# Two-layer hybrid decoder trunk: layers written out, stage ends and LayerNorms token tile by token tile, X transposed on the chip, a new order of the mixer's chunks

## The chip, the cores and the metric

The kernel runs on one core of a Trainium2 chip. The core has five engines that run their own instruction streams and meet at semaphores: TensorE (matmuls, called PE), VectorE (DVE), ScalarE (ACT), GpSimd (POOL) and SyncE (SP), which here only issues DMAs. The metric is the device time of one execution in microseconds; lower is better.

## What is computed

Two layers over 256 tokens of width 1024, everything float32. Each layer:

```
proj = x @ w_in                                  # 17408 columns: 3 groups of q,k,v; ret q,k,v,g; two gates
attn = softmax-weighted sum over 3 groups of dilated causal window attention (8 heads of 128)
ret  = silu(ret_g) * group_norm(retention(rotary(ret_q), rotary(ret_k), ret_v))      (4 heads, values of 512)
mix  = (sigmoid(gate_a) * (attn @ w_attn_proj) + sigmoid(gate_r) * (ret @ w_ret_proj)) @ w_out
x    = layer_norm(ALPHA * x + mix)
ple  = sigmoid(x @ w_ple_gate) * (p @ w_ple_proj)
h    = causal_conv3(x @ w_up) + conv_b;  gate, up = split(h)
x    = layer_norm(ALPHA * x + (gelu(gate) * up) @ w_down + ple)
```

## The kernel before

Tokens lie in two tiles of 128. The weights stream through as 123 chunks a layer, each 1024 x 256 (or 256 x 1024) floats, 1 MB, in a ring of three slots. A chunk goes through a fixed pipe: SP loads it into `raw` (`load`, L226), ACT makes the high half `w_hi` (`to_hi`, L299), DVE subtracts for the low half `w_lo` (`to_lo`, L527), and TensorE takes it in three matmuls for each block (`split_product`: hi*hi, hi*lo, lo*hi, so 48 matmuls of 256 columns for a chunk). `to_hi` of chunk c waits until TensorE has finished chunk c-3, whose slot it takes. Two or three chunks of each layer get their low half on POOL instead (L869).

One pass of the mixer loop (four passes a layer, `Fori` over j inside a `Fori` over the layers) takes 15 chunks. `transposed` products put features on partitions (q, k, gates), `by_token` products put tokens there (values). The pass interleaves softmax attention with the chunks: `scores(0)` after chunk 7, DVE's `mask_and_max` and ACT's `exp`, DVE's `normalise`, `transpose_prob` (after chunks 10 and 13), ACT's copies of the transposed probabilities, and `attend`. The rotary halves of chunks 7 and 8 are DVE's `rotate`; the retention scores follow chunk 10.

After the passes come the projections and `w_out` (24 chunks, `from_mid` accumulates 24 matmuls of 512 columns for each `w_out` chunk into four banks `acc`), the first norm, the position term `ple` (2 chunks of 12 matmuls of 512 columns, 4 gate chunks), and 11 turns of two up chunks and one down chunk. A norm is `layer_norm_start` on DVE (L542 sum with the residual X, L545 statistics), the power -1/2 on POOL (L874), `normalised` on DVE (L560), eight transposes on TensorE (L984), the scale and shift in the transposed layout on DVE (L587, first half) and ACT (L319, second half) into `xT_f` in SBUF, its high half on ACT (L326) and its low half on DVE (`x_low`, L579). X itself is updated by POOL (tile 0, L880, L882) and DVE (tile 1), scaled by ALPHA on POOL, and `ple` is added on POOL (L902 to L906). TensorE runs matmuls on zeros (`keep_clock`, L962) in the norms. Both tiles are normed before the next chunk starts:

```
layer_norm_start(n2, c0)
x_transposed(n2, 0, 0)
normalised(n2, 1)
x_low(n2 + 1, 0)
x_transposed(n2, 0, 1)
x_low(n2 + 1, 1)
```

The listing follows.

Of the kernel before, what the change touches and what calls it, by code (L numbers as in the profile page):

```python
# [15 lines left out]
F32 = mybir.dt.float32  # L16
# [47 lines left out]
USES = (20 + 4 + 2 + NF, 20 + 4 + 2 + NF, 20 + 4 + 2, 4 + 4 + 2)  # L64
U_MERGE = (20, 20, 20, 4)
U_PLE = (24, 24, 24, 8)
U_MLP = (26, 26, 26, 10)
# [24 lines left out]
def program(nc, x, xT, positions, w_in, w_attn_proj, w_ret_proj, w_out, w_up, w_down,  # L92
            w_ple_gate, ple_operands, ln_rows, feature_params, constants, out):
    ctx = ExitStack()
    with ctx:
# [13 lines left out]
        attn_hi = sb("attn_hi", [P, HEADS, SEQ], F32R)  # L109
        attn_lo = sb("attn_lo", [P, HEADS, SEQ], F32R)  # L110
# [3 lines left out]
        mid_hi = sb("mid_hi", [P, 2, 2, SEQ], F32R)  # L114
        mid_lo = sb("mid_lo", [P, 2, 2, SEQ], F32R)
        const = sb("const", [P, NCC])
        feat = sb("feat", [P, NPC])
# [3 lines left out]
        decayed_hi = sb("decayed_hi", [P, 384], F32R)  # L121
        decayed_lo = sb("decayed_lo", [P, 384], F32R)
        zero_r = sb("zero_r", [P, 512], F32R)
        scratch = sb("scratch", [P, 13568])

        def view(start, shape):
# [9 lines left out]
        rv_hi = mid_hi[:, :, :, :].rearrange("p s k t -> p (s k t)").rearrange("p (t n) -> p t n", t=TT)  # L136
        rv_lo = mid_lo[:, :, :, :].rearrange("p s k t -> p (s k t)").rearrange("p (t n) -> p t n", t=TT)

        qk = view(0, (6, 2, SEQ))
        att_v = view(3072, (NG, TT, CH))  # L140
        prob = view(4608, (1152,))
        probT = view(5760, (2, NG, 384))
        roped = view(8064, (2, 2, SEQ))
        rope_c = view(9088, (2, SEQ))
        rope_s = view(9600, (2, SEQ))
        decayed = view(11136, (384,))
        ret_y = view(11520, (TT, RV))
        ret_t = view(9088, (4, SEQ))
        silu = view(12544, (4, SEQ))
# [3 lines left out]
        xT_f = view(4096, (KT, SEQ))  # L153
        ple = view(6144, (TT, D))
        sig = view(8192, (2, 512))
        prod_r = view(9216, (512,))
        prod_a = view(9728, (512,))
        mid = view(10240, (2, SEQ))
        hpad = view(10752, (4, 258))
        conv = view(11784, (4, SEQ))  # L160
        ple_sig = view(12808, (512,))
# [23 lines left out]
        raw_loaded = [sem(f"raw_loaded{s}") for s in range(RING)]  # L185
        hi_ready = sem("hi_ready")
# [3 lines left out]
        const_in, angle_in, x_in, feat_in, rows_in, stored = (sem(n) for n in (  # L190
            "const_in", "angle_in", "x_in", "feat_in", "rows_in", "stored"))
        xT_in = [sem(f"xT_in{t}") for t in range(TT)]
# [24 lines left out]
        x_scaled, residual_ready = sem("x_scaled"), sem("residual_ready")  # L217
# [4 lines left out]


        @block.sync
        def _(sp):
            def load(c0, c, src, width=CE):  # L226
                s = c % RING
# [4 lines left out]
                sp.wait_ge(lo_ready, c0 + c + 1)  # L232
                sp.dma_start(dst, src).then_inc(raw_loaded[s], 16)

            def part(w, l, k0, nk, n0, n):

                v = w.rearrange("l (k p) n -> l p k n", p=P)
                return v[bass.ds(l, 1), :, bass.ds(k0, nk), bass.ds(n0, n)].rearrange("l p k n -> (l p) k n")

            sp.dma_start(const[:, CC_ID:NCC], constants[:, CC_ID:NCC]).then_inc(angle_in, 16)  # L240
            sp.dma_start(xT_f[:, :, 0:P], xT.rearrange("(k p) t -> p k t", p=P)[:, :, 0:P]).then_inc(xT_in[0], 16)
            with sp.Fori(0, DEPTH) as l:
                with sp.Fori(0, NJ) as j:
                    c0 = sp.snap(l * C_LAYER + j * C_MIX)
                    load(c0, 0, part(w_in, l, 0, KT, j * RV + RV0, CH))
                    for c in range(6):
                        load(c0, 1 + c, part(w_in, l, 0, KT, j * CH + (3 * (c // 2) + c % 2) * D, CH))
                    load(c0, 7, part(w_in, l, 0, KT, j * CH + RQ0, CH))
                    load(c0, 8, part(w_in, l, 0, KT, j * CH + RK0, CH))
                    load(c0, 9, part(w_in, l, 0, KT, j * RV + RV0 + CH, CH))  # L250
                    for g in range(NG):
                        load(c0, 10 + g, part(w_in, l, 0, KT, j * CH + (3 * g + 2) * D, CH))
                    for u in range(2):
                        load(c0, 13 + u, part(w_in, l, 0, KT, j * RV + RG0 + u * CH, CH))
                c0 = sp.snap(l * C_LAYER + C_MERGE)
                load(c0, 0, part(w_in, l, 0, KT, GA0, CH))
                load(c0, 1, part(w_in, l, 0, KT, GR0, CH))
                load(c0, 2, part(w_ret_proj, l, 0, KT, 0, CH))
                load(c0, 3, part(w_ret_proj, l, KT, KT, 0, CH))
                load(c0, 4, part(w_attn_proj, l, 0, KT, 0, CH))  # L260
                with sp.Fori(0, NJ - 2) as j:
                    c0 = sp.snap(l * C_LAYER + C_MERGE + j * 6)
                    load(c0, 5, part(w_in, l, 0, KT, j * CH + GA0 + CH, CH))
                    load(c0, 6, part(w_out, l, j * 2, 2, 0, D))
                    load(c0, 7, part(w_in, l, 0, KT, j * CH + GR0 + CH, CH))
                    load(c0, 8, part(w_ret_proj, l, 0, KT, j * CH + CH, CH))
                    load(c0, 9, part(w_ret_proj, l, KT, KT, j * CH + CH, CH))
                    load(c0, 10, part(w_attn_proj, l, 0, KT, j * CH + CH, CH))
                c0 = sp.snap(l * C_LAYER + C_PLE)
                load(c0, -7, part(w_in, l, 0, KT, GA0 + (NJ - 1) * CH, CH))  # L270
                load(c0, -6, part(w_in, l, 0, KT, GR0 + (NJ - 1) * CH, CH))
                load(c0, -5, part(w_ret_proj, l, 0, KT, (NJ - 1) * CH, CH))
                load(c0, -4, part(w_ret_proj, l, KT, KT, (NJ - 1) * CH, CH))
                load(c0, -3, part(w_attn_proj, l, 0, KT, (NJ - 1) * CH, CH))
                load(c0, -2, part(w_out, l, 2 * NJ - 4, 2, 0, D))
                load(c0, -1, part(w_out, l, 2 * NJ - 2, 2, 0, D))
                for u in range(2):
                    load(c0, u, ple_operands[bass.ds(l, 1), u, :, :].rearrange("l p n -> (l p) n"), CE_PLE)
                for j in range(NJ):
                    load(c0, 2 + j, part(w_ple_gate, l, 0, KT, j * CH, CH))  # L280
                c0 = sp.snap(l * C_LAYER + C_MLP)
                load(c0, 0, part(w_up, l, 0, KT, 0, CH))
# [15 lines left out]
        def _(act):  # L298
# [32 lines left out]
            for t in range(TT):  # L331
# [7 lines left out]
                if t == 0:  # L339
                    to_hi(0, 0, 0)  # L340
# [7 lines left out]
            with act.Fori(0, DEPTH) as l:  # L348
# [5 lines left out]
                with act.Fori(0, NJ) as j:  # L354
# [18 lines left out]
                    for c in range(C_MIX):  # L373
# [13 lines left out]
                        if c == 8:  # L387
                            exp(0)
# [824 lines left out]
```

## Time and profile before

| what | value |
|---|---|
| runs of the kernel | 1587.81, 1589.49, 1591.19 us (median 1589.49) |
| profiled execution, first to last instruction | 1586.6 us |
| what the median has beside this span | 2.9 us |
| TensorE busy | 1543.5 us (97%) |
| DVE, ACT, POOL busy | 947.0, 753.7, 81.3 us |
| mean DMA rate | 168 GB/s |

The rows below come from one profiled execution, which is known by its span. In a timeline, a row gives start, length, engine, line of the listing, operation, output and inputs, and in brackets how long the engine had been idle and what it waited for; rows merged into one carry a count. Matmuls overlap, so the distance between starts is the cost of one. [...]

### The profile page before, as it was taken

The page shows a single profiled execution, that of the slowest core. Times are in us where ns is not written, and L with a number is a line of the kernel's source. Part 1 is how long each engine was busy: PE and PEld are TensorE (multiplying, and loading weights), DVE is VectorE, ACT ScalarE, POOL GpSimd, SP SyncE. Part 2 cuts the span into 40 slices and gives each one's busy share as a digit, 9 for nine tenths or more (in the row PEclk, how much of TensorE's full clock was granted, in tenths as well). Part 3 has the DMA queues.
Part 4 walks back from the last instruction along what each step waited for, and adds up shares of the span by engine and source line. Part 5 has one row for each costly group of instructions (what it writes and reads, how often), then busy time and mean ns, then how long its engine had stood idle before and what let it go on. Part 6 is the DMA issues. An engine that isn't in the chain of part 4 may idle for free.

```text
span 1586.6 us, 28993 instructions
## 1 busy us (share of the span) xinstructions
PE 1543.5 (97%) x11795; PEld 1494.1 (94%) x11795; DVE 947.0 (60%) x1013; ACT 753.7 (48%) x806; POOL 81.3 (5%) x45
## 2 busy tenths in 40 slices
PE   7999999999999999999989999999999999899995
PEld 7999999999999989999789999999999999899995
DVE  5644655546544587666756456455464545876666
ACT  5445354454533356555444544544444334465652
POOL 0000000000000041000210000000000001400001
PEclk9999999999999999999989999999999999999998
DMA  9545544444455546556445364453545555555550
GB/s 301 180 135 175 167 134 160 157 159 160 155 190 184 173 159 213 172 185 198 133 151 174 106 210 135 157 177 114 187 157 172 181 178 173 184 184 185 188 185 27
DMA packets 233205, 266.35 MB, mean 168 GB/s; under 512 B 4160, under 2 KB 223808, under 8 KB 232640
## 3 DMA queue, kind: packets, MB, share of 16 engines
q1 hardware_dynamic: 230688, 258.56, 49.4%
q10 hardware_dynamic: 2464, 7.06, 1.2%
q8 instruction: 36, 0.59, 0.2%
q14 instruction: 17, 0.14, 0.0%
HBM read 264.55 MB, written 1.05 MB: 167 GB/s over the span
## 4 chain that ended last, share of the span: by engine, by line
PE 81%; issue 14%; DVE 3%; ACT 1%; DMA 1%; POOL 0%; SPq 0%; DVEq 0%; ACTq 0%; POOLq 0%
PE bank L923 23%; PE bank L924 23%; PE bank L925 23%; PE acc L923 2%; PE acc L924 2%; PE acc L925 2%; PE acc L1020 1%; PE acc L1006 1%; PE acc L1015 1%; DVE xT_lo L579 1%; PE acc L1003 1%; PE acc L1022 1%; DMA raw<-w_in 1%; PE acc L1070 0%; PE acc L1042 0%
## 5 line engine op out<-in xcount | busy, mean ns | idle before, releaser
L527 DVE TENSOR_TENSOR w_lo<-raw,w_hi 128x2048 fp32r<-128x2048 f32 x240 | 559.7, 2333 | 411.7 <-ACT w_hi L304 411.0
L923 PE MATMUL bank<-xT_hi,w_hi 128*128 128x256 f32 x2240 | 636.9, 284 | 0.0
L925 PE MATMUL bank<-xT_hi,w_lo 128*128 128x256 f32 x2240 | 634.5, 283 | 0.0
L924 PE MATMUL bank<-xT_lo,w_hi 128*128 128x256 f32 x2240 | 634.4, 283 | 0.0
L304 ACT ACTIVATE w_hi<-raw 128x2048 fp32r<-128x2048 f32 x246 | 469.4, 1910 | 166.7 <-PE bank L925 94.3
L923 PEld LDWEIGHTS bank<-xT_hi,w_hi 128*128 128x128 f32 x2240 | 430.0, 192 | 1.9 <-DVE w_lo L527 0.4
L924 PEld LDWEIGHTS bank<-xT_lo,w_hi 128*128 128x128 f32 x2240 | 430.1, 192 | 1.5
L925 PEld LDWEIGHTS bank<-xT_hi,w_lo 128*128 128x128 f32 x2240 | 430.1, 192 | 0.0
L923 PE MATMUL bank<-w_hi,xT_hi 128*128 128x256 f32 x768 | 222.5, 290 | 7.3 <-DVE xT_lo L579 6.5
L312 ACT ACTIVATE scratch<-bank 128x512 f32<-128x512 f32 x112 | 67.0, 598 | 332.6 <-PE bank L925 332.5
L924 PE MATMUL bank<-w_lo,xT_hi 128*128 128x256 f32 x768 | 218.8, 285 | 0.0
L925 PE MATMUL bank<-w_hi,xT_lo 128*128 128x256 f32 x768 | 218.5, 285 | 0.0
L923 PEld LDWEIGHTS bank<-w_hi,xT_hi 128*128 128x128 f32 x768 | 148.7, 194 | 10.8 <-DVE xT_lo L579 8.7
L924 PEld LDWEIGHTS bank<-w_lo,xT_hi 128*128 128x128 f32 x768 | 148.8, 194 | 0.2
L925 PEld LDWEIGHTS bank<-w_hi,xT_lo 128*128 128x128 f32 x768 | 148.7, 194 | 0.0
L813 DVE SCALAR_TENSOR_TENSOR scratch<-scratch,feat 128x256 f32<-128x256 f32 x176 | 77.6, 482 | 66.5 <-ACT scratch L484 60.6
L923 PE MATMUL acc<-w_hi,mid_hi 128*128 128x512 f32 x240 | 94.0, 392 | 0.9 <-DVE mid_lo L532 0.9
L924 PE MATMUL acc<-w_lo,mid_hi 128*128 128x512 f32 x240 | 93.8, 391 | 0.0
L925 PE MATMUL acc<-w_hi,mid_lo 128*128 128x512 f32 x240 | 93.5, 389 | 0.0
L925 PE MATMUL bank<-ret_hi,w_lo 128*128 128x256 f32 x256 | 72.5, 283 | 0.0
L924 PE MATMUL bank<-ret_lo,w_hi 128*128 128x256 f32 x256 | 72.5, 283 | 0.0
L923 PE MATMUL bank<-ret_hi,w_hi 128*128 128x256 f32 x256 | 72.5, 283 | 0.0
(156 smaller groups left out, 1478.6 us busy)
## 6 DMA issues: line engine op xcount, KB each, us to landing
raw<-w_in SPq DMA_DIRECT2D x136, 1024.0 KB, 5.0
raw<-w_up SPq DMA_DIRECT2D x44, 1024.0 KB, 5.1
raw<-w_down SPq DMA_DIRECT2D x22, 1024.0 KB, 4.8
raw<-w_ret_proj SPq DMA_DIRECT2D x16, 1024.0 KB, 5.0
raw<-w_attn_proj SPq DMA_DIRECT2D x8, 1024.0 KB, 4.9
raw<-w_out SPq DMA_DIRECT2D x8, 1024.0 KB, 5.1
raw<-w_ple_gate SPq DMA_DIRECT2D x8, 1024.0 KB, 4.9
scratch<-ln_rows ACTq DMA_DIRECT2D x4, 1024.0 KB, 5.6
```

Source lines behind the costliest of these rows:

```text
L304: nc.scalar.activation(w_hi[:, s, :], raw[:, s, :], ACT.Copy).then_inc(hi_ready, 1)
L312: nc.scalar.activation(dst, src, func, scale=scale).then_inc(bank_read[b], 1)
L527: nc.vector.tensor_tensor(w_lo[:, s, :], raw[:, s, :], w_hi[:, s, :].bitcast(F32), ALU.subtract).then_inc(lo_ready, 1)
L579: nc.vector.tensor_tensor(xT_lo[v], xT_f[v], xT_hi[v].bitcast(F32), ALU.subtract)\
L813: ins = nc.vector.scalar_tensor_tensor(out=conv[:, 2 * half + b, :], in0=hpad[:, 2 * half + b, tap:tap + SEQ], scalar=feat[:, bass.ds(i * ...
L923: mm(dst, st_hi, mv_hi, start=start, stop=False)
L924: mm(dst, st_hi, mv_lo, start=False, stop=False)
L925: return mm(dst, st_lo, mv_hi, start=False, stop=stop)
L1003: mm(acc[0][:, g * P:(g + 1) * P], qk[:, 2 * g, a, 0:P], qk[:, 2 * g + 1, a, 0:P], start=True, stop=True)
L1006: ins = mm(acc[1 + g // 2][:, (g % 2) * SEQ:(g % 2 + 1) * SEQ], qk[:, 2 * g, a, P:SEQ], qk[:, 2 * g + 1, a, :], start=True, stop=True)
L1015: ins = nc.tensor.transpose(acc[g][:, o * P:(o + 1) * P], prob[:, src:src + P], ident)
L1020: mm(acc[a][:, 0:SEQ], att_v[:, g, 0, a * P:(a + 1) * P], probT[:, a, g, 0:SEQ], start=(g == 0), stop=False)
```

## The change

The loop over the layers is written out, and so is the first pass of the mixer loop in each layer; the other loops stay. What moves:

- Start: the input xT is no longer read. SP loads X in two tiles, and TensorE transposes them into `acc`; ACT copies the high halves and DVE subtracts the low halves straight from there. The first chunk is loaded and split in two halves. The constants and both layers' parameters are loaded by SP between early chunks.
- Mixer: the chunks come as rv0, rv1, v of group 0, three pairs q and k, ret q, ret k, v of groups 1 and 2, two ret_g. `scores(0)` follows chunk 9, the retention scores and `transpose_prob(0)` chunk 11, `transpose_prob(1)` chunk 14. `attend(0)` writes `bank[1]`.
- Stage ends: `last_mids` adds the last chunks for tile 0 first, then for tile 1. For the feed-forward part three down chunks are kept for it, the up chunks of the last two turns come before, and the last chunk gets a slot of its own in the buffer of `attn`.
- Norms: each tile is summed, normed, transposed, scaled in place in `acc` and split there; the next stage's first two or three chunks run their first half (`token_half`) as soon as tile 0 is ready. `keep_clock` stays only at the start. ALPHA*X is folded into DVE operations; the position term is added by DVE in the first feed-forward turn; POOL updates both tiles of X after the low halves. In the last norm DVE alone writes X, in two fused operations, and tile 0 is stored first.

```
+        def w_slot(l, c):
+            return RING if c == LAST else (c + 2 * l) % RING
+        def freed(l, c):
+            return c if l and c < RING else c + 1
 # SP
+            x_tile(0)
+            sp.dma_start(raw[:, 0, 0:CE // 2]..., part(w_in, 0, 0, 4, RV0, CH)).then_inc(first_loaded, 16)
+            sp.dma_start(raw[:, 0, CE // 2:CE]..., part(w_in, 0, 4, 4, RV0, CH)).then_inc(raw_loaded[0], 16)
+            x_tile(1)
...
 # ACT
-                act.wait_ge(chunk_done, c0 + c + 1)
+                act.wait_ge(chunk_done, g + freed(l, c) if isinstance(g, int) and g == l * C_LAYER else g + c + 1)
...
+                take_h(L0, TAIL + 2, 0, n + 1, NF - 1)
+                to_hi(l, L0, R0, TAIL + 5)
+                to_hi(l, L0, R0, TAIL + 6)
+                gelu(turn + 1)
+                take_h(L0, TAIL + 3, 1, n + 1, NF - 1)
+                mid_high(n + 2, slot=2)
+                if l < DEPTH - 1:
+                    to_hi(l + 1, g, r, 0)
+                    to_hi(l + 1, g, r, 1)
+                    x_high(n2 + 2, 0, l, 1)
+                    to_hi(l + 1, g, r, 2)
+                    x_high(n2 + 2, 1, l, 1)
...
 # DVE, mixer
-                        if c == 7:  rotate(0)
-                        if c == 8:  mask_and_max(0); rotate(1)
-                        if c == 9:  normalise(0)
+                    to_lo(l, g, c + 2)
+                    if c == 9:  rotate(0)
+                    if c == 10: mask_and_max(0); rotate(1)
+                    if c == 11: normalise(0)
...
 # DVE, first norm
+                merge(L0, (C_PLE - 4, C_PLE - 3), NJ - 1, nm + NJ, slot=1)
+                to_lo(l, L0, C_PLE)
+                summed(n2, 0)
+                summed(n2, 1)
+                mean_and_variance(n2, 0)
+                normalised(n2, 0)
+                to_lo(l, L0, C_PLE + 1)
+                x_transposed(l, n2 + 1, 0, 0)
+                summed(n2, 2)
+                x_low(n2 + 1, 0)
+                summed(n2, 3)
+                mean_and_variance(n2, 1)
+                normalised(n2, 1)
+                to_lo(l, L0, C_PLE + 3, behind=True)
+                x_transposed(l, n2 + 1, 0, 1)
+                x_low(n2 + 1, 1)
...
+                taps(0, turn, 0)
+                taps(1, turn, 0)
+                nc.vector.scalar_tensor_tensor(out=X[:, :, :], in0=X[:, :, :], scalar=ALPHA, in1=ple, ...)
...
 # DVE, end of layer 0
+                    to_lo(l + 1, g, 0)
+                    summed(n, 0)
+                    summed(n, 1)
+                    mean_and_variance(n, 0)
+                    normalised(n, 0)
+                    x_transposed(l, n + 1, 1, 0)
+                    x_low(n + 1, 0)
+                    summed(n, 2); summed(n, 3); mean_and_variance(n, 1); normalised(n, 1)
+                    to_lo(l + 1, g, 2, behind=True)
+                    x_transposed(l, n + 1, 1, 1); x_low(n + 1, 1)
...
 # POOL
+                rstd(n2, 0)
+                to_lo(l, L0, C_PLE + 2)
+                rstd(n2, 1)
+                update_x(n2)                     # waits for xT_lo_ready, then both tiles: mult, mult, add, add
+                rstd(n2 + 1, 0)
+                if l < DEPTH - 1:
+                    to_lo(l + 1, L0 + C_LAYER, 1)
+                rstd(n2 + 1, 1)
+                if l < DEPTH - 1:
+                    update_x(n2 + 1)
...
 # TensorE, start of layer 1
+                            x_tile_ready(2 * l, 0)
+                            for c3 in range(3):
+                                weights_ready(g, c3)
+                                token_half(l, c3, c3, 0)
+                                if c3 == 1:
+                                    transpose_y(2 * l - 1, 1)
+                            x_tile_ready(2 * l, 1)
+                            for c3 in range(3):
+                                token_half(l, c3, c3, 1)
...
+                    if c == 11:
+                        pe.wait_ge(roped_ready, it2 + 2)
+                        ...                      # retention scores
+                        transpose_prob(0)
...
+                def last_mids(mids, n, between=None):
+                    for t in range(TT):
+                        for i, (c, slot) in enumerate(mids):
+                            if t and i == len(mids) - 1 and between is not None:
+                                transpose_y(between, 0)
+                            if t == 0:
+                                pe.wait_ge(mid_lo_ready, n + i + 1)
+                                weights_ready(L0, c)
+                            ins = mid_tile(l, L0, c, t, slot, part)
```

## Rows read from the trace of the kernel before

**Rows 1.** Part 1 of the page: busy us, share, instructions of TensorE.

```profile
PE 1543.5 (97%) x11795; PEld 1494.1 (94%) x11795; DVE 947.0 (60%) x1013; ACT 753.7 (48%) x806; POOL 81.3 (5%) x45
```

**Rows 2.** Windows: us, busy us of each engine, TensorE clock, DMA share, GB/s.

```profile
216.15:262.46 46.31, 46.31 (x389) 46.31 (x387) 21.72 (x12) 22.85 (x21) 0.00 (x0) 1.00 0.48 159
545.06:595.75 50.69, 47.05 (x292) 42.11 (x291) 41.91 (x43) 24.34 (x28) 20.13 (x8) 0.93 0.51 166
772.70:819.20 46.50, 37.74 (x231) 33.82 (x231) 33.72 (x41) 19.06 (x24) 17.69 (x8) 0.89 0.37 118
1559.30:1586.60 27.30, 11.42 (x50) 8.82 (x49) 17.43 (x25) 2.14 (x4) 6.07 (x4) 0.80 0.10 40
```

**Rows 3.** Timeline of the start: start us, us, engine, line, operation [idle before].

```profile
7.75 1.28 ACT L338 ACT_TABLE_LOAD   x1 [7.75 <-DMA scratch<-xT]
...
12.23 2.29 DVE L527 TENSOR_TENSOR w_lo<-raw,w_hi 128x2048 fp32r<-128x2048 f32 x1 [1.16 <-ACT w_hi L304]
...
14.67 0.58 PE L923 MATMUL bank<-w_hi,xT_hi 128*128 128x256 f32 x1 [0.29 <-DVE w_lo L527]
...
21.07 0.28 PE L923 MATMUL bank<-xT_hi,w_hi 128*128 128x256 f32 x1
```

**Rows 4.** Chain that ended last, in order of time: start us, us, what.

```profile
262.46 0.67 PE acc L1003 x6
263.13 1.30 PE acc L1006 x6
...
595.91 0.93 PE acc L957 x4
```

**Rows 5.** Timeline of ACT, then DVE, third mixer pass of layer 0.

```profile
271.75 1.90 ACT L304 ACTIVATE w_hi<-raw 128x2048 fp32r<-128x2048 f32 x1
...
277.74 0.61 DVE L691 TENSOR_SCALAR scratch<-scratch,stat 128x768 f32<-128x768 f32 x1
```

**Rows 6.** Timeline of layer 0, first norm, several engines.

```profile
553.45 0.69 DVE L542 TENSOR_TENSOR scratch<-X,acc 128x512 f32<-128x512 f32 x1
...
557.88 0.81 DVE L560 TENSOR_SCALAR scratch<-scratch,stat 128x1024 f32<-128x1024 f32 x1 [1.22 <-POOL stat L874]
...
560.05 1.03 PE L984 MATMUL acc<-const,scratch 128*128 128x128 f32 x8
...
560.69 1.37 DVE L587 TENSOR_SCALAR scratch<-acc,feat 128x128 f32<-128x128 f32 x4 [0.23 <-PE acc L984]
...
561.06 4.55 POOL L869 TENSOR_TENSOR w_lo<-raw,w_hi 128x2048 fp32r<-128x2048 f32 x1
...
561.97 4.20 DVE L560 TENSOR_SCALAR scratch<-scratch,stat 128x1024 f32<-128x1024 f32 x1
...
565.58 2.79 POOL L880 TENSOR_TENSOR X<-scratch 128x1024 f32<-128x1024 f32 x1
566.09 5.63 DVE L579 TENSOR_TENSOR xT_lo<-scratch,xT_hi 128x512 fp32r<-128x512 f32 x2
...
573.70 1.29 DVE L579 TENSOR_TENSOR xT_lo<-scratch,xT_hi 128x512 fp32r<-128x512 f32 x2 [0.70 <-ACT xT_hi L326]
```

**Rows 7.** Timeline of DVE, first feed-forward turn of layer 0.

```profile
611.74 4.49 DVE L527 TENSOR_TENSOR w_lo<-raw,w_hi 128x2048 fp32r<-128x2048 f32 x2
```

**Rows 8.** Timeline of TensorE, end of layer 0.

```profile
772.76 0.40 PE L923 MATMUL acc<-w_hi,mid_hi 128*128 128x512 f32 x1
...
778.00 0.39 PE L925 MATMUL acc<-w_hi,mid_lo 128*128 128x512 f32 x1
...
778.86 0.49 PE L923 MATMUL acc<-w_hi,mid_hi 128*128 128x512 f32 x1 [0.47 <-DVE mid_lo L532]
...
799.83 0.57 PE L923 MATMUL bank<-w_hi,xT_hi 128*128 128x256 f32 x1 [5.19 <-DVE xT_lo L579]
```

**Rows 9.** Windows: the dummy matmuls of layer 1, first norm.

```profile
1353.69:1357.21 3.52, 3.52 (x11) 2.25 (x9) 3.52 (x2) 1.50 (x4) 3.44 (x2) 0.54 0.81 275
```

**Rows 10.** Timeline of the end of the run.

```profile
1582.25 0.84 SPq L293 DMA_DIRECT2D out<-X  x2
```

More of the change, by code:

```diff
@@ L151, in program @@
+        rope_s = view(7424, (2, SEQ))
+        ret_t = view(6912, (4, SEQ))
+        qk = view(7936, (6, 2, SEQ))
+        att_v = view(11008, (NG, TT, CH))
         ln_gb = view(0, (2, D))
         Y = view(2048, (TT, D))
[L153 to L160, printed above, removed]
@@ new lines, in _ @@
+            x_high(0, 0)
+            act.wait_ge(first_loaded, 16)
+            nc.scalar.activation(w_hi[:, 0, 0:CE // 2], raw[:, 0, 0:CE // 2], ACT.Copy).then_inc(first_hi, 1)
+            act.wait_ge(raw_loaded[0], 16)
+            nc.scalar.activation(w_hi[:, 0, CE // 2:CE], raw[:, 0, CE // 2:CE], ACT.Copy).then_inc(hi_ready, 1)
+            x_high(0, 1)
+            to_hi(0, 0, 0, 1)
+            to_hi(0, 0, 0, 2)
+            for l in range(DEPTH):
+                L0 = l * C_LAYER
+                R0 = l * (16 * C_LAYER // RING)
+                n2 = 2 * l
+                mixer(l, 0)
+                with act.Fori(1, NJ) as j:
+                    mixer(l, j)
+                g = L0 + C_MERGE
+                r = R0 + 16 * C_MERGE // RING
+                act.wait_ge(ret_lo_ready, (l + 1) * NJ)
+                nm = l * (NJ + NF)
@@ new lines, in _ @@
+                turn = l * NF + NF - 2
+                n = nm + NF - 2
+                to_hi(l, L0, R0, TAIL + 1)
+                to_hi(l, L0, R0, TAIL + 2)
+                mid_high(n)
+                take_h(L0, TAIL, 0, n, NF - 2)
+                to_hi(l, L0, R0, TAIL + 3)
+                gelu(turn)
+                take_h(L0, TAIL + 1, 1, n, NF - 2)
+                to_hi(l, L0, R0, TAIL + 4)
+                mid_high(n + 1, slot=1)
+                take_h(L0, TAIL + 2, 0, n + 1, NF - 1)
@@ L833, in _ @@
                 taps(1, turn, 0)
-                with dve.Fori(0, NF - 1) as i:
-                    c0 = dve.snap(l * C_LAYER + C_MLP + i * 3)
+                for t in range(TT):
+                    dve.wait_ge(x_updated[t], n2 + 1)
+                dve.wait_ge(ple_ready, (l + 1) * NJ)
+                nc.vector.scalar_tensor_tensor(out=X[:, :, :], in0=X[:, :, :], scalar=ALPHA, in1=ple,
+                                               op0=ALU.mult, op1=ALU.add).then_inc(residual_ready, 1)
+                with dve.Fori(0, NF - 3) as i:
+                    g = dve.snap(L0 + C_MLP + i * 3)
@@ L1158, in constant_table @@
+                for i in (NF - 2, NF - 1):
+                    for half in range(2):
+                        up(L0, TAIL + 2 * (i - NF + 2) + half, half, i)
+                last_mids(((TAIL + 4, 0), (TAIL + 5, 1), (TAIL + 6, 2)), nm + NF - 3,
+                          between=2 * l + 1 if l < DEPTH - 1 else None)
 def constant_table():
```

1377 lines of the change are left out of this document (719 added, 658 removed).

## Prediction, made before the changed kernel was run

> **What bounds the kernel now.** I read the page first, then the windows view of each stage's end, then the timeline engine by engine there. On the page TensorE is busy for 97% of the span [rows 1]; the reader is to see that only 43 us are idle, so a gain can come only from that idle time and from dummy work. Inside the mixer there is nothing to win: a stretch with eight whole chunks and the j loop's back jump just ahead is busy for 46.31 of 46.31 us, 0.12 us a matmul, 5.76 us a chunk of 48 [rows 2]. A chunk of 24 matmuls of 512 columns costs 5.24 / 23 x 24 = 5.45 us [rows 8]. The idle time lies in four kinds of place. The start: the first product waits for the first chunk's low half, until 14.67, and its chunk lasts 6.40 [rows 3]. The first norm of each layer: 50.7 us pass from the last projection chunk to the fourth gate chunk's end, of which only 41.45 are wanted work (below) [rows 2]. The end of layer 0: 46.5 us from its last up chunk to the third mixer chunk's end, and the last 27.3 us of the run [rows 2].
>
> What makes a norm long is seen in the DVE rows: normalising tile 0 took 0.81, tile 1 4.20, while POOL held a 4.55 us subtraction; x_low took 5.63 for a pair beside POOL's update of X and 1.29 without it [rows 6]. DVE operations with two SBUF inputs, and SBUF-to-SBUF scalar ones, wait for POOL's to end; those that read PSUM do not (the 1.37 us of L587 beside the 4.55).
>
> **The change part by part**, against the profiled span of 1586.6 us; the median of the runs, 1589.49, is 2.9 above it, and a difference of span is carried over unchanged.
>
> **Start: -3.6.** X tiles replace xT and the first chunk comes in halves, with the second chunk's load no longer held behind the angles. No row shows tile 0's landing; xT's first half, as many bytes, let ACT begin at 7.75 [rows 3]; I take 5.5, as an estimate, since X's rows are eight times as long. Eight transposes cost 1.03 [rows 6], doubled for a cold clock: 7.5. Two copies of 512 elements, some 1.2 by the 1.90 of 2048 [rows 5]: 8.7. Halves of the weights at 1.0 each on ACT, 1.2 on DVE (half of 1.90 and 2.29 [rows 3, 5]): low halves at 11.0 and 12.2. TensorE starts at 11.1, needs 5.76 and some 0.6 for the clock as before (6.40 against 5.76 [rows 3]): first chunk done at 17.4 instead of 21.07. Bounds: 0 if tile 0 comes as late as xT and its copies queue behind it (TensorE at 14.7), -5 if it comes 1.5 sooner.
>
> **Mixer order: +3.2.** Two more token-by-token chunks now lead, so everything later sits two chunks later, but retention scores and transpose_prob(0) come one chunk earlier after the scores than before. Count from the start of scores(0), 262.46 [rows 4]. ACT began the next high copy, behind exp, at 271.75: 9.3 later [rows 5]; it ends at 11.2, to_lo at 13.5, and normalise(0), 1.1 long by its larger half of 0.61 [rows 5], at 14.6, since the new DVE order puts that to_lo ahead of it. TensorE gets there after scores 1.97 [rows 4], two chunks 11.5 and the retention scores, some 0.9 by the 1.30 of six such matmuls: 14.35. With the hand-over it waits some 0.4, eight times. Queued behind it are the next value chunk and scores(1), so it is not made up. transpose_prob(1) also moves one chunk later; its copies (three of about 0.4) hide under attend(0), which has its own bank now. Bounds 0 to 8 us.
>
> **First norm: -6.8 twice.** From the last projection chunk's end, T: the last two w_out chunks now go tile 0, then tile 1. The product, sum, copy and subtraction of mid (512 elements each, 0.69 [rows 6] or a little less) are ready at T+3.0, after only 2.7 of cover: wait 0.4. Four half chunks end at T+11.3. Tile 0's chain, behind one to_lo that ends at 6.5: two sums with statistics 2.8 (four of 0.69), aggregation and POOL's power 1.2 (estimates for operations on single columns), normalise 0.81: T+11.3, just in time. Transposes 1.03, 24 position matmuls 5.45: T+17.9. The first gate chunk's low half is POOL's: it starts behind DVE's to_lo of the chunk before (13.6) and takes 4.55: wait 0.45. The half chunk and tile 1's transposes hide tile 1's chain, but the second gate chunk's to_lo stands behind normalise(1) on DVE: 20.95 + 2.29 = 23.25, wait 1.2; then tile 1's high and low parts, wait 0.3. Work 10.9 + 2.06 + 5.45 + 23.04 = 41.45, waits 2.5: T+43.9 against 50.7. x_low now reads PSUM, and POOL's update_x waits for it, so it blocks nobody here. Its four operations (2.3 to 2.8 each [rows 6]) then share the port with the next to_lo's; taken in turns these come at T+31, 36 and 43.5, wanted at 32.4, 38.2 and 44.9: covered.
>
> **Residual on DVE: +2.4 twice.** ALPHA*X + ple leaves POOL for DVE, between taps(1) and to_lo(3) of the first feed-forward turn. That to_lo ran from 611.74 and ended at about 613.95 (two in 4.49 [rows 7]), while TensorE, which began the stage's four clears at 595.75 and needs 0.93 for them [rows 4] and three chunks after, wanted it at 613.96: no margin. 2048 elements cost 2.29 like to_lo [rows 3], or 2.8 by four times the 0.69 of 512 [rows 6]; I take 2.3, the same length, and 0.1 for restarting.
>
> **End of layer 0: -10.9, and +1.8 for the clock.** Three w_down chunks are kept for the end. From the last up chunk's end, D, the mid products were ready at D+6.10 (772.76 to 778.86), 0.64 behind the cover of 5.45 [rows 8]. Now to_hi of the last w_down chunk, whose wait still counts that up chunk although it has a slot of its own, stands ahead of gelu and take_h on ACT: 1.9 and some 0.6 more, D+8.6, a wait of 3.1. Then: third chunk's tile 0 to 11.3, two tile-1 halves to 16.75; meanwhile to_hi and to_lo of the next chunk 0 (to 11.95), sums, power and normalise to 16.65. Transposes 17.85, last half 20.55, tile 0's copies and subtractions 21.4 (wait 0.9), two half chunks, tile 1's transposes, 28.25; third half behind to_lo(2), 28.5 to 31.4; tile 1 ready 31.8; three half chunks 40.5; chunk 3's to_lo behind update_x, 0.6. So 41.1 against 46.5 + 5.45 (one w_down chunk more is counted). The dummy matmuls are gone. After a gap of 3.3 us eight of them (and the transposes' tail) took 3.52 us at a granted clock of 0.54, so nearly all at the lower level of 1.2 GHz: about half, 1.75, was lost [rows 9]; after the gap in front of 799.83 [rows 8] a whole mixer chunk ran to 807.69. I charge 1.8 for the new gap of 3.1; bounds 0 and 2.7.
>
> **End of the run: -4.5, +1.8 for the clock.** The same wait, four half chunks to D+19.5, sum, statistics and aggregation 1.85, two fused operations on 1024 elements at about 1.25 each, 24.3; then only one 512 KB store follows: from the second issue (1582.25 + 0.42) to 1586.6 is 3.9 [rows 10]. D+28.2 against 27.3 + 5.45.
>
> **Unrolled layers: 0.** The stretch with the back jump shows no idle time [rows 2], so by the row the branches that go are worth nothing. [...]
>
> Sum: -3.6 + 3.2 - 13.6 + 4.8 - 10.9 + 1.8 - 4.5 + 1.8 = -21.0: span 1565.6, time **1568.5**.
>
> **The rivals.**
> *A, POOL takes the port first.* At layer 0's end POOL has to_lo of chunk 1 queued right behind its power. Chunk 1's high copy ends at D+16.15 (after the first tile-1 half, 14.05, and 1.9), normalise(0) starts at 15.85: a margin of 0.3. If POOL is first, normalise waits as the 4.20 us one did [rows 6]: +4.7, **1573**. [...]
> *B, the small waits do not appear*: no clock loss (3.6) and no mixer wait (3.2): **1561.7**. For it: both are worked out with margins near their error.
> *C, no change: update_x keeps the port.* If POOL's four operations, 10 us at 2.5, ran without DVE between, the to_lo at T+31 would come at 38.9, 6.4 late, and its like at three norms: 19.2 back, **1587.7**. Against it: the first x_low after 565.58 got in before POOL's next operation [rows 6].
> *D, slower: the mixer's softmax chain.* All else is -24.2, so from 3.0 us of wait per pass on, eight passes eat it; that is one more to_lo with its high copy (4.2) ahead of normalise(0): 8 x 4.2 - 24.2 = +9.4, **1599**. Against it: my order of both queues puts one there, not two.
>
> **How the numbers follow.** Forecast 0.57 (own range 1563 to 1573), A 0.2, B 0.12, C 0.05, D 0.06. The range holds forecast, A and B with the start's bounds: 1559 to 1577. What a measurement can tell from no change is 0.2%, 3.2 us: faster 0.89, same 0.05, slower 0.06.
>
> **What would show it.** TensorE's first product near 11; gaps of some 0.4 in front of transpose_prob(0) in each pass; 44 us from projection to fourth gate chunk; a 2 us gap before the first turn's fourth up chunk; a gap of 3 us in the last w_down chunks with slow matmuls behind it; 28 us from last up chunk to end. It is wrong if normalise(0) is long at layer 0's end (A), if to_lo is long beside update_x (C), or if the passes grow by over 3 us (D).

## The result, and the profile after

Over four runs each the changed kernel took 1576.21 us (1575.19 to 1578.88) and the kernel before 1589.20 (1587.81 to 1591.19): ratio 0.9924, 95% interval 0.9912 to 0.9937. The profiled execution's span fell from 1586.6 to 1573.9, by 12.7 us, where the prediction had 21.0: the sign is right, and 8.3 us of the gain are missing; the time is 7.7 above the forecast, at the upper end of the range of 1559 to 1577 (by the ratio, on the 1589.49 that the prediction started from, it is 1577.4).

The head of the page, first TensorE's row [rows 1], then the queue that loads instructions:

```profile
PE 1536.2 (98%) x11770; PEld 1486.1 (94%) x11770; DVE 932.6 (59%) x1002; ACT 753.7 (48%) x807; POOL 65.7 (4%) x36
...
q8 instruction: 86, 1.41, 0.4%
```

TensorE is busy 7.3 us less, mostly because 41 of the 51 dummy matmuls have gone, and idle for 37.7 us of the span in place of 43.1. What ended that idle time is listed by the waits of TensorE (the output and the line that waited, behind the arrow what it waited for; total us, times, longest):

```profile
PE bank L1041 <- issue: 8.2, 6, 1.8
PE acc L1041 <- DVE mid_lo L608: 5.8, 4, 2.7
PE bank L1041 <- DVE w_lo L603: 4.8, 3, 2.1
PE acc L1111 <- DMA X<-x: 4.3, 2, 3.7
PE bank L1042 <- issue: 2.0, 2, 1.0
...
PE bank L1041 <- DVE xT_lo L657: 1.5, 4, 0.7
PE bank L1041 <- POOL w_lo L993: 1.2, 2, 0.6
```

The largest group, 10.2 us with the fifth row, has the releaser "issue": TensorE waited for nothing that the trace records. No step of the prediction has it as a loss. The other rows are its steps: mid's low part at the layers' ends (2.75 each), the residual sum's delay (2.08 each, 4.15 together), tile 0's load, and the small waits of the norms (0.15, 0.59 and 0.24 in the first norm of layer 0).

The windows of the three stages that were shown before [rows 2]: the first norm of layer 0 with its gate chunks, the end of layer 0, the end of the run:

```profile
549.85:593.07 43.22, 42.18 (x281) 38.13 (x281) 36.73 (x38) 22.03 (x27) 19.78 (x7) 1.00 0.52 170
766.73:808.66 41.93, 38.16 (x234) 33.51 (x232) 27.65 (x38) 19.73 (x25) 14.49 (x7) 0.96 0.38 126
1544.85:1573.90 29.05, 18.40 (x74) 14.39 (x72) 17.61 (x24) 4.46 (x6) 3.05 (x2) 0.90 0.09 37
```

All three went nearly as worked out: 43.2 (predicted 43.9), 41.9 (predicted 41.1 and 1.8 for the clock) and 29.05 (28.2 and 1.8). The missing gain lies elsewhere, and the timeline of TensorE at the first back jump of the mixer loop shows where (start, duration):

```profile
214.04 1.04 PE L1223 MATMUL acc<-const,scratch 128*128 128x128 f32 x8
216.89 0.38 PE L1041 MATMUL bank<-w_hi,xT_hi 128*128 128x256 f32 x1 [1.82 <-issue]
...
218.67 0.28 PE L1043 MATMUL bank<-w_hi,xT_lo 128*128 128x256 f32 x1
219.71 0.39 PE L1041 MATMUL bank<-w_hi,xT_hi 128*128 128x256 f32 x1 [0.76 <-issue]
```

After a pass's last transposes TensorE stands for 1.8 us, runs 15 matmuls, and stands for another 0.8. From one pass's last transposes to the next (214.04 to 317.62) take 103.58; a pass that no jump precedes takes 100.49 (113.55 to 214.04), as before (100.45). The same is seen at each of the four back jumps: 3.09, 2.95, 3.03 and 3.08 too long, 12.15 in all. Before, passes were of one length with six such jumps. The DMA view of 230 to 300 us, in the middle of a pass, tells the two apart (packets, MB, share); after:

```profile
q1 hardware_dynamic: 12463, 12.57, 55.1%
q8 instruction: 5, 0.08, 0.5%
issues: line engine op xcount, KB each, median us to landing
```

and in the kernel before the instruction queue has no row there:

```profile
q1 hardware_dynamic: 12916, 13.01, 56.6%
issues: line engine op xcount, KB each, median us to landing
```

The loop's code is brought in again while it runs, at 16.4 KB a packet (1.41 MB by 86). Before, it was brought in once a layer, in the first pass, and no packet came in the three passes behind that (none from 114 to 417 us).

### The profile page after: what moved, and what is told of

It is laid out like the page before. It is cut to its first block, busy times and chain, and to the rows that moved or that the text cites. A ratio compares the mean times of both kernels' runs of the same rounds, so it can differ in the third digit from the quotient of the medians.

```text
span 1573.9 us, 28048 instructions
## 1 busy us (share of the span) xinstructions
PE 1536.2 (98%) x11770; PEld 1486.1 (94%) x11770; DVE 932.6 (59%) x1002; ACT 753.7 (48%) x807; POOL 65.7 (4%) x36
## 3 DMA queue, kind: packets, MB, share of 16 engines
q8 instruction: 86, 1.41, 0.4%
## 4 chain that ended last, share of the span: by engine, by line
PE 93%; DVE 2%; issue 2%; ACT 2%; POOL 1%; DMA 0%; POOLq 0%; DVEq 0%; ACTq 0%; SPq 0%
PE bank L1041 26%; PE bank L1042 25%; PE bank L1043 25%; PE acc L1041 3%; PE acc L1042 3%; PE acc L1043 3%; PE acc L1132 1%; PE acc L1141 1%; PE acc L1129 1%; PE acc L1146 1%; PE bank L1146 1%; POOL w_lo L993 1%; DVE w_lo L603 1%; PE acc L1223 0%; DMA X<-x 0%
## 5 line engine op out<-in xcount | busy, mean ns | idle before, releaser
L603 DVE TENSOR_TENSOR w_lo<-raw,w_hi 128x2048 fp32r<-128x2048 f32 x240 | 562.7, 2346 | 412.6 <-ACT w_hi L364 412.2
L364 ACT ACTIVATE w_hi<-raw 128x2048 fp32r<-128x2048 f32 x243 | 463.9, 1911 | 161.5 <-PE bank L1043 94.0
L1041 PEld LDWEIGHTS bank<-w_hi,xT_hi 128*128 128x128 f32 x768 | 147.2, 192 | 15.4 <-issue 12.7
L1041 PE MATMUL acc<-w_hi,mid_hi 128*128 128x512 f32 x224 | 87.7, 392 | 0.3 <-DVE mid_lo L608 0.3
L1042 PE MATMUL acc<-w_lo,mid_hi 128*128 128x512 f32 x224 | 87.5, 391 | 0.0
L1043 PE MATMUL acc<-w_hi,mid_lo 128*128 128x512 f32 x224 | 87.2, 389 | 0.0
L393 ACT ACTIVATE mid_hi<-scratch 128x512 fp32r<-128x512 f32 x30 | 18.9, 631 | 112.0 <-DVE scratch L909 69.9
```

The source lines that it names most:

```text
L364: nc.scalar.activation(slot_hi[w_slot(l, c)], raw[:, s, :], ACT.Copy).then_inc(hi_ready, 1)
L393: nc.scalar.activation(mid_hi[:, slot, :, :], mid, ACT.Copy).then_inc(mid_hi_ready, 1)
L603: nc.vector.tensor_tensor(slot_lo[s], raw[:, raw_slot(c), :], slot_hi[s].bitcast(F32), ALU.subtract).then_inc(lo_ready, 1)
L1041: mm(dst, st_hi, mv_hi, start=start, stop=False)
L1042: mm(dst, st_hi, mv_lo, start=False, stop=False)
L1043: return mm(dst, st_lo, mv_hi, start=False, stop=stop)
```

## The experiments

### Is it the place of the loop's code?

In one pass of the mixer loop the trace of the changed kernel records 1,655 instructions on TensorE: 811 matmuls, 811 weight loads and 33 others (1,661 in layer 1; 1,658 before). In the straight code of e2_unrolled 29 packets of 16.4 KB came between 21 and 477 us, while 7,417 instructions were recorded: 256 a packet, 64 bytes each. From these figures I estimate a pass at 106 KB, or 6.5 blocks, where a block is one packet's 256 instructions and the place of an instruction, which `head_slot` sets for the loop's first, is its number in its block, 0 to 255. By this estimate the loop touches seven blocks when it begins at place 137 or ahead of it (7 x 256 - 1,655; 131 in layer 1), else eight. Where it begins in the kernel before and in the changed one no trace shows. The theory: eight do not stay on the engine, seven do, and it lies in seven before and in eight after. Three kernels move or remove the jump and change nothing else of the work.

e1_aligned puts the loop's first instruction at the head of a block:

```
-                with pe.Fori(1, NJ) as j:
+                with nc.Fori(1, NJ, engines=[mybir.EngineType.PE], head_slot={mybir.EngineType.PE: 0}) as j:
                     mixer(l, j)
```

> The changed kernel, with only the first instruction of TensorE's mixer loop moved to the start of a 16 KB block of code, so that its 1,654 instructions of 64 bytes (106 KB) touch seven blocks, not eight. Theory (place): in the changed kernel the loop touches eight blocks and part of it is fetched again at each of four back jumps (1.5 to 1.8 us and 0.8 to 1.0 us of idle time, and passes of 103.5 us against 100.5). Seven blocks stay on the engine: the gaps go, passes are 100.5, the span falls by 12.4 to about 1561.5, time about 1564, instruction packets of the queue fall from 86 to some 50. Rival (peeling): the jump costs because the first pass stands apart and the loop's registers are worked out anew after the jump, wherever the code lies: gaps stay at 2.6, span 1574. Rival (a wait on another engine that the trace does not name): gaps stay, span 1574.

Measured: 1565.88 us, ratio to the kernel before 0.9862 (0.9845 to 0.9878), span 1563.4. The jump at 214 in its timeline:

```profile
214.08 1.04 PE L1223 MATMUL acc<-const,scratch 128*128 128x128 f32 x8
214.88 0.36 PE L1041 MATMUL bank<-w_hi,xT_hi 128*128 128x256 f32 x1
```

and its page:

```profile
q8 instruction: 51, 0.84, 0.2%
```

No idle time at any of the four jumps, passes of 100.49. One gap of 1.46 is left, where layer 1 enters the loop (that pass took 102.22); it is most of the 1.9 by which the span is above what was expected. The padding ahead of the loop's head is jumped over there, but layer 0 enters in the same way without a gap, so why it comes is open.

e2_unrolled writes the passes out on TensorE alone (`for j in range(1, NJ)`).

> The changed kernel with all four mixer passes of a layer written out on TensorE alone, so that it has no back jump there; the other engines keep their loops. Theory (the jump with its fetch costs): gaps behind the old jumps go, span about 1561.5, the same as with the loop moved to a block's start; instruction packets rise to about 76 plus some. Rival (a wait on another engine, whose loops still jump): gaps of 2.6 stay, span 1574. Rival (long straight code starves the engine too): stalls at every 16 KB block of code, span above 1574.

Measured: 1564.95 us, 0.9854 (0.9838 to 0.9870), span 1562.8, 75 packets, all passes 100.49 or 100.50. ScalarE, VectorE and POOL kept their loops, so no wait on them made the gaps, and the straight code, 24 packets more than in e1_aligned, cost nothing.

e3_before_shifted is the kernel before with its loop at place 208:

```
-                with pe.Fori(0, NJ) as j:
+                with nc.Fori(0, NJ, engines=[mybir.EngineType.PE], head_slot={mybir.EngineType.PE: 208}) as j:
```

> The kernel before, with only the first instruction of TensorE's mixer loop moved to place 208 of 256 in a block, so that its 1,658 instructions touch eight blocks in place of seven. Theory (place): six back jumps (three per layer) now cost 3.1 us each as in the changed kernel, 18.6 us in all: span about 1605, time 1608, and instruction packets in the middle of the mixer, where the kernel before has none. Rival (the jumps of the changed kernel cost for another reason than the place of the code): span 1586.6, no gaps.

Measured: 1599.49 us, 1.0072 (1.0055 to 1.0089), span 1597.1. The first jump:

```profile
114.62 1.04 PE L1070 MATMUL acc<-const,scratch 128*128 128x128 f32 x8
117.39 0.38 PE L923 MATMUL bank<-w_hi,xT_hi 128*128 128x256 f32 x1 [1.73 <-issue]
```

All six jumps show such a gap (1.37 to 1.73), and 90 packets came in place of 36. The kernel before is made slower by 10.5 us with no instruction of its work changed, which shuts out the peeled first pass as the cause. The size was wrong: 1.8 us a jump (passes of 102.09 to 102.45 for 100.45), not 3.1, since the second gap is missing. In the changed kernel it comes 15 matmuls (layer 0) or 13 (layer 1) behind the jump. Why it comes there, and not here, no run shows.

e9_slot128, e10_slot144 and e12_slot176 ask how sharp the border is. By the estimate above, at place 128 the loop ends 9 instructions ahead of the eighth block, at 144 it ends 7 inside it, at 176 39 inside (the expectations count one instruction more). These are layer 0's figures; layer 1's loop is six longer, so there it ends 3 ahead, 13 inside and 45 inside.

> The changed kernel with TensorE's mixer loop starting at place 128 of the 256 in a block of code: its 1,656 instructions end at place 1,784 of the 1,792 of seven blocks. Theory (the number of blocks that the loop touches decides): seven blocks, so no idle time at the four jumps, passes of 100.5, span 1561 to 1564 as with place 0. Rival (a jump is free only where its target stands at the head of a block): gaps as in the changed kernel, span about 1569 to 1574.

> The same with place 144: the loop ends eight instructions inside an eighth block. Theory (number of blocks): part of it is fetched again in each pass, so a gap of 1.4 to 1.8 us with TensorE's matmuls behind each of four jumps and passes of about 102.3, as in the shifted kernel before; but no second gap, since 112 instructions (some 6 us of matmuls) are left in the target's block: span 1568 to 1571, 30 and more instruction packets more than with place 128. Rival (the distance to the block's head decides, gradually): the same as with place 128, within 1 us.

> The changed kernel with TensorE's mixer loop starting at place 176 of a block, so that it ends 40 instructions inside an eighth block, where place 144 had it end 8 inside and only one of four jumps stalled. Theory (with place 144 the jump mostly comes before the engine has fetched beyond the eighth block; with 40 instructions there, 2 us or so of matmuls, it has): all four jumps stall, passes of 102.3 behind them, no second gap (80 instructions, 4.8 us, are left in the target's block): span 1563.4 + 4 x 1.9 = 1571, 86 packets or so. Rival (a stall is a matter of chance wherever there are eight blocks): one or two of four stall, span 1565 to 1568.

Measured: place 128 gave 1564.86 us, 0.9847 (0.9832 to 0.9862), no gap, 51 packets: the target need not stand at a block's head. Place 144 gave 1567.64 us, 0.9861 (0.9845 to 0.9877), with runs from 1563.9 to 1569.8; three of its four jumps were free (no packet in layer 0's pass from 214 to 315 us) and one, in layer 1, cost 3.4 us, with seven packets and the pass behind it 103.88 long:

```profile
987.44 1.04 PE L1223 MATMUL acc<-const,scratch 128*128 128x128 f32 x8
991.59 0.38 PE L1041 MATMUL bank<-w_hi,xT_hi 128*128 128x256 f32 x1 [3.12 <-issue]
```

Place 176 gave 1571.43 us, 0.9893 (0.9877 to 0.9910): all four jumps stall (gaps of 1.30 to 1.73, passes of 102.05 to 102.49), 88 packets. So neither the plain count nor chance is right: with the loop in seven blocks (place 0 and 128) the jumps were free, with 39 and 45 instructions in the eighth (place 176) all four stalled, and with 7 and 13 (place 144) one of four did. What decides a jump there no run shows; the race of the fetch with the jump that the expectation has fits the three places, but no view sees what the engine holds.

e7_hint leaves the loop where it was and adds a prefetch hint for the jump (`hint_back_edge=True` in place of the slot), one instruction at the head of each pass.

> The changed kernel with a prefetch hint for the mixer loop's back jump on TensorE at the head of each pass, the code's place nearly as it was (one instruction more). Theory (the jump waits for its target's code to be fetched): if the engine can hold the target's block until the jump, the first of the two gaps (1.5 to 1.8 us) goes at each of four jumps, and if later blocks follow at once the second (0.8 to 1.0) too: span down by 6 to 12.4. Rival (the hinted block is dropped again before the end of a pass that is longer than what the engine holds): gaps as before, span 1574.

Measured: 1563.53 us, 0.9847 (0.9832 to 0.9862), span 1561.7, no gap, passes of 100.50, 50 packets. The fetches inside the passes stop too (no packet from 214 to 314 us, where the changed kernel has 10 from 214.04 to 317.62). So a loop that is one instruction longer than the changed kernel's, and is not moved, can stay on the engine; why the hint makes it stay is not shown.

### The start

e4_start sends tile 0 of X ahead and holds the weights back until the identity has landed:

```
+            x_tile(0)
             sp.dma_start(const[:, CC_ID:NCC], constants[:, CC_ID:NCC]).then_inc(ident_in, 16)
-            x_tile(0)
+            sp.wait_ge(ident_in, 16)
```

> The changed kernel with the load of X tile 0 issued ahead of all others, and SyncE waiting for the identity's load to land before it issues the weight halves and all later loads. Theory (tile 0 lands at 8.2 because the two weight halves, issued 0.5 and 0.9 us behind it, share the DMA engines): the first transpose starts at 5.5 to 6.5 in place of 8.23, and the first product at about 11.5 to 12.5 in place of 13.65, if the halves land by 9.5. Rival (tile 0's load takes its 7 us by itself): first transpose still at 8 or a little before, and the weights 4 us later: first product at 14 to 16, span up by 1 to 3 us.

Measured: 1578.51 us, 0.9937 (0.9920 to 0.9954). TensorE's first rows in the changed kernel:

```profile
8.23 1.94 PE L1111 MATMUL acc<-const,X 128*128 128x128 f32 x8 [3.71 <-DMA X<-x]
...
12.32 1.10 PE L1111 MATMUL acc<-const,X 128*128 128x128 f32 x8 [0.62 <-DMA X<-x]
13.65 0.36 PE L1041 MATMUL bank<-w_hi,xT_hi 128*128 128x256 f32 x1 [0.23 <-DVE w_lo L696]
```

and in e4_start:

```profile
5.57 1.97 PE L1112 MATMUL acc<-const,X 128*128 128x128 f32 x8 [1.04 <-DMA const<-constants]
...
13.09 0.69 PE L1112 MATMUL acc<-const,X 128*128 128x128 f32 x2 [3.85 <-DMA X<-x]
```

Without the weights beside it, tile 0 is there by 5.57, 2.7 us sooner, of which 0.43 is its earlier issue (0.75 for 1.18): in the changed kernel it shares the DMA engines with the two weight halves behind it. But the first product came later, at 14.71, not sooner as I had expected, because tile 1's transposes stand ahead of it on TensorE and its load had slipped. Only the part about the landing stands.

### The end of a layer and the residual sum

e5_tail lowers one count, so that the high copy of the last w_down chunk does not wait for the last up chunk:

```
         def freed(l, c):
 
+            if c == LAST:
+                return c - 2
             return c if l and c < RING else c + 1
```

> The changed kernel; ScalarE's high copy of the last w_down chunk now waits for two chunks earlier than the last up chunk, since its slot is its own. Theory (the prediction's: that copy stands in the queue ahead of gelu and take_h and makes them late): the copy moves from 766.99 to about 765.5, gelu follows at 767.4, take_h of the last half at 768.0, taps at 769.8, mid's low part at about 773.7: the gap in front of the first of the three w_down chunks falls from 2.74 to 1.3 to 1.5 us at both layers' ends, span down by 2.4 to 2.9, time about 1573.5. Rival (the taps on VectorE, or the gate before them, set the gap, and the copy was covered): the gap stays at 2.7, span 1574.

The chain at the end of layer 0 in the changed kernel, by the timeline:

```profile
766.99 1.92 ACT L364 ACTIVATE attn<-raw 128x2048 fp32r<-128x2048 f32 x1 [1.48 <-PE bank L1043]
768.81 0.61 ACT L543 ACTIVATE scratch<-scratch 128x512 f32<-128x512 f32 x1
...
774.36 0.69 DVE L608 TENSOR_TENSOR mid_lo<-scratch,mid_hi 128x512 fp32r<-128x512 f32 x1 [0.69 <-ACT mid_hi L393]
...
775.10 0.50 PE L1041 MATMUL acc<-attn,mid_hi 128*128 128x512 f32 x1 [2.75 <-DVE mid_lo L608]
```

and in e5_tail:

```profile
764.12 1.92 ACT L366 ACTIVATE attn<-raw 128x2048 fp32r<-128x2048 f32 x1
765.92 0.63 ACT L545 ACTIVATE scratch<-scratch 128x512 f32<-128x512 f32 x1
...
772.63 0.50 PE L1043 MATMUL acc<-attn,mid_hi 128*128 128x512 f32 x1 [1.56 <-DVE mid_lo L610]
```

The copy no longer waits, gelu (L543 in the one, L545 in the other) follows at once, and the gap falls from 2.75 to 1.56, a little above the 1.3 to 1.5 that was worked out. The time is 1571.63 us, 0.9897 (0.9882 to 0.9912), 4.6 less than the changed kernel's, where the gaps account for 2.4.

e6_residual moves ALPHA*X + ple from the first feed-forward turn to behind the gated product of the next to last turn (`gated(turn, nm + NF - 2)`), with its waits.

> The changed kernel with the residual sum ALPHA*X + ple moved on VectorE from the first feed-forward turn to the next to last, behind that turn's gated product. Theory (the prediction's: the sum delays the fourth up chunk's low copy by its own length, and only there is no margin): the gaps of 2.08 and 2.07 go and no new one comes, since in the steady turns the low copies end some 5 us before TensorE wants them: span down by 4.1 to about 1569.8, time about 1572. Rival (the first turn is late by itself, behind the norm): the gap stays, at 0.5 to 2. Rival (no turn has room): a gap of about 2 shows up at the new place, span 1574.

In the changed kernel the sum (L923) holds up the first of two low copies (L603), and TensorE waits for it:

```profile
608.97 2.28 DVE L923 SCALAR_TENSOR_TENSOR X<-X,scratch 128x2048 f32<-128x2048 f32 x1
611.17 4.48 DVE L603 TENSOR_TENSOR w_lo<-raw,w_hi 128x2048 fp32r<-128x2048 f32 x2
...
613.51 0.39 PE L1041 MATMUL bank<-xT_hi,w_hi 128*128 128x256 f32 x1 [2.08 <-DVE w_lo L603]
```

Moved, it makes no gap there or at the new place: 1569.13 us, 0.9881 (0.9866 to 0.9896), 7.1 less than the changed kernel's, where the two gaps account for 4.15. Each layer's stretch with the sum fell by 3.7, 1.6 more than the gap.

The rest in both is the clock. Windows of the changed kernel behind the residual gap, and behind the gaps at the end of layer 0 and of the run (the granted clock, a share of the full one, is the figure behind POOL's count; DMA share and GB/s follow):

```profile
613.51:619.00 5.49, 5.49 (x45) 5.49 (x46) 3.94 (x5) 2.71 (x5) 0.00 (x0) 1.00 0.83 276
775.10:780.70 5.60, 5.60 (x17) 4.45 (x18) 4.40 (x5) 1.03 (x1) 0.00 (x0) 0.70 0.28 80
1553.23:1558.80 5.57, 5.57 (x17) 4.43 (x18) 2.28 (x4) 0.00 (x0) 0.00 (x0) 0.69 0.00 1
```

A mean of 0.70 over 5.6 us is 1.7 us lost, near the 1.6 before behind the norm's gap (3.52 us at 0.54 [rows 9]). In e6_residual the gap at the layer's end is still 2.75, yet the clock behind it is 1.00; in e5_tail it is 1.00 behind both gaps. So in the profiled runs of either the loss was gone, though only one of the two gaps was changed. That the edits took it away is not shown: e5_tail's profiled run is the fastest of its four, the other three had mean clocks of 0.995 to 0.998, and e12_slot176, which leaves both gaps as they were, has 1.00 behind both in layer 0.

### Together

e8_best has the passes written out, e5's count and e6's place; e11_best_hint has the hinted loop in place of the passes written out.

> The changed kernel with three edits together: TensorE's mixer passes written out, the last w_down chunk's high copy no longer held by the last up chunk, and the residual sum in the next to last feed-forward turn. If the three causes are separate places on TensorE's path, their sums add: 1562.8 (span with the passes written out) less 2.4 to 2.9 less 4.1 gives a span of about 1556, time about 1558, ratio to the kernel before 0.981. If one of them only uncovers another wait, the span is 1558 to 1561.

> The three edits together, with the mixer loop kept on TensorE and a prefetch hint for its jump in place of the passes written out. If the hint keeps all the jumps free, as it did alone (no gaps, span 1561.7), the span is that of the three edits with the passes written out, 1551.6 within 1.5, with 25 instruction packets fewer. If the hint's effect hangs on where the loop lies, gaps of 1.5 us come back: span 1556 to 1564.

Measured: 1553.61 us, 0.9783 (0.9769 to 0.9796), span 1551.6, and 1553.66, 0.9779 (0.9766 to 0.9792), span 1551.9, 50 packets. Both beat the two kernels of this case, by 2.2% and 1.4%. What is left of TensorE's waits in e8_best:

```profile
PE acc L1113 <- DMA X<-x: 3.9, 2, 3.4
PE acc L1043 <- DVE mid_lo L610: 3.4, 4, 1.6
PE bank L1088 <- DVE stat L667: 1.6, 1, 1.6
PE bank L1043 <- DVE xT_lo L659: 1.4, 4, 0.7
```

The span is 11.2 below e2_unrolled's: 4.15 and 2.4 of gaps, and 4.7 that I put down to the clock (0.999 on average in the one, 0.995 in the other; three of the four gaps of e2_unrolled have 5.6 us at 0.70 behind them, neither of the two that are left in e8_best has), of which the expectation had nothing.

## Why the prediction was right or wrong

**Wrong: "Unrolled layers: 0".** This is the step that failed: 12.15 us, more than the whole miss. It looked at one stretch behind a jump that was free [rows 2] and took the jump for free, where the loop's place made it so. Writing out the layers and the first passes moved the loop, and a move alone makes a free jump cost 1.8 us (e3_before_shifted). The runs show the stall (gaps of 1.45 to 1.82 us at the four jumps) in passes in which the loop's code is brought in again (10 packets from 214.04 to 317.62), and they show a loop in seven blocks, by the estimate above, that stays (e9_slot128: no packet from 214 to 315 us). The prediction rested on a row of the kernel before, whose loop stayed too (no packet from 114 to 417 us), so that row could not show the stall. And none of the rivals had the jump as a loss.

**Start, -3.6: -1.35 measured** (last transposes of the first pass at 113.55 against 114.90). Tile 0 landed at 8.2, not 5.5, for the most part because the weight halves share the engines (5.57 without them, in e4_start); that the longer rows of X make it land sooner was an estimate, and no run shows that by itself; and tile 1's transposes, which the sum left out, stand ahead of the first product. The rest of the step held: the transposes took 1.94, at a granted clock of 0.50, for the 2.06 of the doubled row [rows 6]. The term lies within its bounds of 0 and -5.

**Mixer order, +3.2: some 0.2 measured** (0.04 in each of six passes). In the second pass, from scores(0) at 172.01:

```profile
186.13 0.62 DVE L759 TENSOR_SCALAR scratch<-scratch,stat 128x768 f32<-128x768 f32 x1
...
186.34 0.61 PE L1196 MATMUL acc<-scratch 128*128 128x128 f32 x4
186.80 0.44 PE L1141 MATMUL acc<-const,scratch 128*128 128x128 f32 x2
```

The probabilities are ready 14.74 after the scores begin (predicted 14.6), but TensorE gets there at 14.79, not 14.35: the retention scores took 1.32 (185.48 to 186.80) where 0.9 was charged. The margin is nothing and the wait is nothing; rival D had 8 x 4.2 hanging on this.

**First norm, -13.6: -14.96 measured** (167.1 to 159.63 and 159.61 from one stage's clears to the next's). Three of the four waits are there at 0.15, 0.59 and 0.24 for 0.4, 0.45 and 0.3; the wait of 1.2 for the second gate chunk's low copy did not come. The low copies beside POOL's update of X did become long, 3.70, 3.87 and 4.49 for 2.28, by the timeline of DVE and the first pair of POOL:

```profile
575.78 6.82 POOL L1005 TENSOR_TENSOR X<-scratch 128x1024 f32<-128x1024 f32 x2 [6.62 <-DVE xT_lo L657]
576.63 3.70 DVE L603 TENSOR_TENSOR w_lo<-raw,w_hi 128x2048 fp32r<-128x2048 f32 x1 [0.99 <-ACT w_hi L364]
...
587.48 4.49 DVE L603 TENSOR_TENSOR w_lo<-raw,w_hi 128x2048 fp32r<-128x2048 f32 x1
```

They ended 30.5, 34.9 and 42.1 us behind the last projection chunk (549.85) where the prediction had 31, 36 and 43.5, and TensorE waited for none of them. So the low copies got in beside POOL's operations, as the step had it (the first ended at 580.33, within POOL's first pair, which ran to 582.60), and rival C did not come, although the sign that the prediction named for it, a long low copy beside update_x, did.

**Residual, +4.8: +4.15 measured.** The mechanism was the one named (e6_residual).

**End of layer 0, -9.1 with the clock: -9.29. End of the run, -2.7 with the clock: -3.60.** The gap that was 0.47 before [rows 8] was 2.75 for 3.1, and the clock lost 1.7 for 1.8. Of the gap, 1.2 was due to the copy (e5_tail); what is left is the chain of taps, product and mid's parts. Rival A did not come: normalise(0) took 0.82 at 782.26.

Measured terms: -1.35 + 0.2 + 12.15 - 14.96 + 4.15 - 9.29 - 3.60 = -12.7. Without the jumps the sum would have been -24.9, a time of 1564.6, between the forecast and rival B; the forecast came as near as it did by luck, because the terms that were charged too high offset part of the one that was left out.

Some figures of the prediction are off by little: the first norm's waits add up to 2.35, not 2.5; the steps listed for the end of the run end at D+23.85, not 24.3; and 3.52 us at 0.54 are 1.6 us lost, not 1.75.

## What to carry to other kernels

Here a large loop's back jump was priced by where its code lay, not by its length alone: by the estimate from the packets, seven blocks of 16.4 KB were free (place 0 and 128), and eight, but for a few instructions, cost a gap of 1.30 to 1.73 us (place 176 and, in the kernel before, 208). Look at the instruction queue's packets inside the loop, and where there are any, move the loop's head, hint the jump or write the loop out. An edit that only moves such a loop can cost 10 us far away from where it was made (e3_before_shifted), so compare the length of passes that no edit touched before a stage's own gain is judged. A stretch that shows no stall prices the mechanism for that place only.

## What the runs showed of the hardware

At the border the stall is not steady: at place 144, with the loop's end 7 (layer 0) and 13 (layer 1) instructions into the eighth block by the estimate, one jump of four, in layer 1, cost 3.4 us and three nothing, and runs spread over 5.9 us. Away from it the size varies too: a jump with two gaps cost 2.95 to 3.09 us in the changed kernel and 2.46 to 3.48 in e5_tail and e6_residual, where the loop lies in the same place.

The granted clock does not follow a gap's length alone. Behind the residual gap of 2.08 us it was 1.00 in the changed kernel and 0.69 in e1_aligned; behind the 2.75 at the end of layer 0 it was 0.70 in the one and 1.00 in the other. The two windows of e1_aligned:

```profile
607.47:613.00 5.53, 5.53 (x33) 5.53 (x34) 3.98 (x5) 2.75 (x5) 0.00 (x0) 0.69 0.80 275
770.55:776.10 5.55, 5.55 (x24) 4.61 (x25) 4.35 (x5) 1.02 (x1) 0.00 (x0) 1.00 0.27 69
```

Each fall was to a granted clock of 0.50 and cost 1.7 us. (In the changed kernel, from 777.15 to 778.86, matmuls of 512 columns start 0.43 us apart at 0.50, 1.2 columns a ns; from 779.78 on they start 0.23 apart at 1.00.) In these two executions layer 0 had one fall, at either gap; e10_slot144, with the same two gaps, had 0.70 behind both, and e12_slot176 behind neither. What decides it is open.
